# Dots against the normed rows in SBUF, and a unit's end moved into the next unit's dots

## The diff under test

Dots read `h2`, and `fin` moves.

VectorE's dots take `h2` in SBUF as their second operand; the step `hp` and the copy into PSUM go. The transposes that make `h2` become a step of their own (`rows2`), behind the norm; for units 4 and 9 it goes to the head of a later list of the plan. The step `fin` of unit u-1 goes into unit u: behind the fourth of its `u` steps (two rows each), and ahead of all of them in units 4 and 5. `h2` has two buffers; the write of one waits until the dots of the unit before last are done.

```diff
@@ def joined(p, t):
-    return [...] + [(("norm", p, a, 1), 10) for a in tiles]
+    return [...] + [(("norm", p, a, 1), 8) for a in tiles] \
+        + [(("rows2", p, t), 2)]
@@ def plan():
-            out += [("hp", u)] + steps
-        else:
-            out.append(("hp", u))
-        out += spread(rest, beside_u.get(u, []), dense.get(u, 1.0))
+        steps = steps + spread(rest, beside_u.get(u, []), dense.get(u, 1.0))
+        if u:
+            ahead_of_end = 0 if u in (U0[2] - 1, U0[2]) else [i for i, step in enumerate(steps) if step[0] == "u"][3] + 1
+            steps.insert(ahead_of_end, ("fin", u - 1))
+        out += steps
         out.append(("gelu", u))
         out += spread([(("v", u, c), 1) for c in range(NCV)], beside_v[u], dense.get(u, 1.0))
-        out.append(("fin", u))
-    return out + [("y", NU - 1)]
+    return out + [("fin", NU - 1), ("y", NU - 1)]
@@ TensorE
-                if which:
-                    copied()
-                    for i in range(2):
-                        transposes([normed_home(p, t)[:, 4 * i + c, :] for c in range(4)])
+            def normed_rows(k, p, t):
+                pe.wait_ge(C["te"], after(("norm", p, t, 1), "te"))
+                for i in range(2):
+                    transposes([normed_home(p, t)[:, 4 * i + c, :] for c in range(4)])
@@ ScalarE
-            def normed_rows(k, u):
-                ...
-                    copy(acc[:, cols], h2[:, u % 2, cols]).then_inc(C["hp"], 1)
+            def normed_rows(k, p, t):
+                n, u = before(k, "tp"), U0[p] + t
+                if u >= 2:
+                    act.wait_ge(C["gu"], H * TOPK * (u - 1))
+                for i in range(2):
+                    copy(h2[:, u % 2, 512 * i:512 * (i + 1)].rearrange("p (c t) -> p c t", t=P), got_t(n + i))\
+                        .then_inc(C["te"], 1)
@@ VectorE, dots
-                    dve.wait_ge(C["hp"], 2 * (u + 1))
+                    dve.wait_ge(C["te"], after(("rows2", p, u - U0[p]), "te"))
...
-                    v.tensor_tensor_reduce(rows, rows, acc[:, :], 1.0, 0.0, ALU.mult, ALU.add, dot[:, n:n + 1])\
+                    v.tensor_tensor_reduce(rows, rows, h2[:, u % 2, :], 1.0, 0.0, ALU.mult, ALU.add, dot[:, n:n + 1])\
```

More of the change, by code:

```diff
@@ L127, in joined @@
     tiles = served(p, t)
-    return [(("outp", p, t, i), 5 * len(tiles)) for i in range(N_OUT // WCH)] + [(("norm", p, a, 1), 10) for a in tiles]
+    return [(("outp", p, t, i), 5 * len(tiles)) for i in range(N_OUT // WCH)] + [(("norm", p, a, 1), 8) for a in tiles] \
+        + [(("rows2", p, t), 2)]
 def searched(p, t):
@@ L196, in plan @@
                 1: queries(1, 1)[-1:] + spread_pairs(choice(1, 1), spread_pairs(modulations(1, 0, N_ADA // 2), attention(1, 2))),
-                2: spread_pairs(choice(1, 2), norms(2, 0) + projections(2, 0, 0, 20)) + projections(2, 0, 20)
+                2: [(("rows2", 1, 3), 2)] + spread_pairs(choice(1, 2), norms(2, 0) + projections(2, 0, 0, 20)) + projections(2, 0, 20)
                 + scans(2, 0, 1),
@@ L201, in plan @@
                 5: keys_values(3)[6:] + spread_pairs(attention(3, 0), outputs(3)) + [(("keys", 3), 0)] + queries(3, 0),
-                6: queries(3, 1)[-1:] + spread_pairs(choice(3, 1), attention(3, 2)), 7: searched(3, 2) + choice(3, 2),
+                6: queries(3, 1)[-1:] + spread_pairs(choice(3, 1), attention(3, 2)), 7: [(("rows2", 3, 3), 2)] + searched(3, 2) + choice(3, 2),
                 8: [(("score", 3, 3), 6)] + choice(3, 3),
@@ L207, in plan @@
         out += alone(ahead.get(u, []))
-        rest = [(("u", u, c), 1) for c in range(NCU)]
+        rest, steps = [(("u", u, c), 1) for c in range(NCU)], []
         if u in entry:
             steps, rest = chosen_and_read(*entry[u])
-            out += [("hp", u)] + steps
-        else:
-            out.append(("hp", u))
-        out += spread(rest, beside_u.get(u, []), dense.get(u, 1.0))
+        steps = steps + spread(rest, beside_u.get(u, []), dense.get(u, 1.0))
[3 more added lines that the diff above has]
+        out += steps
         out.append(("gelu", u))
         out += spread([(("v", u, c), 1) for c in range(NCV)], beside_v[u], dense.get(u, 1.0))
-        out.append(("fin", u))
-    return out + [("y", NU - 1)]
+    return out + [("fin", NU - 1), ("y", NU - 1)]
 PLAN = plan()
@@ L247, in raises @@
     if name == "norm":
-        n = 4 if a[2] else 2
-        return {"ms": 1, "rt": 1, "xn": 1, "tp": n, "te": n}
+        return {"ms": 1, "rt": 1, "xn": 1, "tp": 2, "te": 2}
+    if name == "rows2":
+        return {"tp": 2, "te": 2}
     if name == "inp":
@@ L297, in raises @@
         return {"tk": 1, "ge": 1, "ix": 1, "tp": 1, "te": 1}
-    if name == "hp":
-        return {"hp": 2}
     if name == "u":
@@ L546, in build @@
             "xh",
-            "hp",
             "y",
@@ L984, in _ @@
             pe.wait_ge(s_zero, 2)
-            do = {"norm": norm, "inp": project, "hg": recurrence, "hgo": from_state, "latT": latents_T, "kn": keys_T,
+            do = {"norm": norm, "rows2": normed_rows, "inp": project, "hg": recurrence, "hgo": from_state, "latT": latents_T, "kn": keys_T,
                   "va": values, "q": queries, "sc": scores, "pv": head, "outp": output, "wq": peer_queries, "score": sub_key_scores,
@@ L1240, in _ @@
                   "kn": keys_T, "va": values, "q": queries, "sc": scores, "pv": head, "outp": output,
-                  "wq": peer_queries, "score": sub_key_scores, "soft": soft, "hp": normed_rows, "gelu": gelu, "v": sum_v,
+                  "wq": peer_queries, "score": sub_key_scores, "soft": soft, "rows2": normed_rows, "gelu": gelu, "v": sum_v,
                   "fin": finish, "y": result}
@@ L1541, in dots @@
             def dots(k, u, c):
+                p = max(q for q in range(4) if U0[q] <= u)
                 if c == 0:
-                    dve.wait_ge(C["hp"], 2 * (u + 1))
+                    dve.wait_ge(C["te"], after(("rows2", p, u - U0[p]), "te"))
                 for i in range(CU):
```

## The computation

```python
def peer(h, w_q, sub_keys, u, v):              # for each block of 128 tokens
    ...
    ue = u[idx]                                # idx: 128 tokens x 8 heads x 16
    act = jax.nn.gelu(jnp.einsum('td,thkd->thk', xb, ue).astype(jnp.float32), approximate=False)
    ve = v[idx]
    return jnp.einsum('thk,thkd->td', (gate * act).astype(xb.dtype), ve)
...
h2 = rmsnorm(x, P['norm_ffn'][l]) * (1 + scale2) + shift2
x = x + gate2 * peer(h2, P['peer_wq'][l], P['peer_keys'][l], P['peer_u'][l], P['peer_v'][l])
```

## The kernel as it stood

| | |
|---|---|
| median of 3 runs | 4718.09 us (4703.0 to 4728.67) |
| profiled execution, its own time | 4721.87 us |
| its span in the trace | 4720.1 us |
| mean granted TensorE clock | 0.74 |
| busy: PE, DVE, POOL, ACT | 60%, 61%, 52%, 13% |
| gathers (q0, software_dynamic) | 1342.34 MB of 1586.38 MB; 72.9% of 16 DMA engines' span |
| HBM | 335 GB/s over the span |

### One profiled run, no edit

One profiled execution on the slowest core, in us unless ns is written; L12 is line 12 of the kernel. 1 busy time (PEld: TensorE's weight loads), 2 busy tenths in 40 slices (PEclk: granted clock), 3 DMA queues, 4 the chain that ended last, 5 costly groups with the idle time before them and its releaser, 6 DMA issues. The chain is left out here.

```text
span 4720.1 us, 51245 instructions
## 1 busy us (share of the span) xinstructions
PE 2830.3 (60%) x18894; PEld 1796.3 (38%) x18894; DVE 2880.6 (61%) x7112; ACT 606.2 (13%) x1305; POOL 2435.0 (52%) x2565
## 2 busy tenths in 40 slices
PE   6668767774477777417496753784367657216135
PEld 5554744363334664214174353252342444000000
DVE  1329684239745773886876569216965852984850
ACT  2211112211111111110111110211011100000000
POOL 0015345114465455764666744444457666677775
PEclk9678867775787688758697885786688579556556
DMA  6459668357999999999999987797889999999999
GB/s 228 136 187 346 262 208 298 121 201 287 359 402 395 377 359 414 396 417 364 361 411 384 392 343 271 278 351 279 314 352 412 368 383 391 366 420 419 405 420 368
DMA packets 440728, 1586.38 MB, mean 336 GB/s; under 512 B 54560, under 2 KB 56992, under 8 KB 438688
## 3 DMA queue, kind: packets, MB, share of 16 engines
q0 software_dynamic: 368640, 1342.34, 72.9%
q1 hardware_dynamic: 71840, 240.76, 13.8%
HBM read 1579.47 MB, written 3.44 MB: 335 GB/s over the span
## 5 line engine op out<-in xcount | busy, mean ns | idle before, releaser
L670 POOL DMA_INDIRECT ring<-in_peer_u,eidx x1280 | 1208.3, 944 | 1456.5 <-DVE dot L1548 679.1
L670 POOL DMA_INDIRECT ring<-in_peer_v,eidxT x1280 | 1226.4, 958 | 806.1 <-PE acc L964 444.7
L1548 DVE CUSTOM_DVE_ANT_0 ring<-ring,acc 128x1024 f32<-128x1024 f32 x1280 | 1505.1, 1217 | 139.4 <-DMA ring<-in_peer_u,eidx 124.2
L964 PE MATMUL acc<-ring,wz 128*32 128x512 f32 x5120 | 846.7, 757 | 376.9 <-DMA ring<-in_peer_v,eidxT 363.8
L964 PEld LDWEIGHTS acc<-ring,wz 128*32 128x32 f32 x5120 | 135.8, 121 | 866.0 <-issue 812.6
L917 PE MATMUL pp<-hT,wring 128*128 128x128 f32 x2560 | 322.1, 286 | 48.1 <-DMA wring<-in_w_q 46.6
L917 PEld LDWEIGHTS pp<-hT,wring 128*128 128x128 f32 x2560 | 306.8, 199 | 83.5 <-DMA wring<-in_w_q 56.2
L754 PE MATMUL pp<-wring,hT 128*128 128x128 f32 (+1 forms) x2240 | 279.5, 289 | 34.3 <-DMA wring<-in_w_in_tail 19.2
L754 PEld LDWEIGHTS pp<-wring,hT 128*128 128x128 f32 x2240 | 273.7, 205 | 52.2 <-DMA wring<-in_w_in_tail 20.5
L712 PE MATMUL tb<-ident,gl 128*128 128x128 f32 x10 | 4.6, 460 | 423.6 <-DVE gl L1555 423.6
L748 PE MATMUL pp<-hT,wring 128*128 128x128 f32 (+2 forms) x960 | 231.4, 403 | 20.0 <-DMA wring<-in_w_in 11.3
(11 more groups left out here) (207 smaller groups left out, 3617.7 us busy)
## 6 DMA issues: line engine op xcount, KB each, us to landing
wring<-in_w_q SPq DMA_DIRECT2D x128, 512.0 KB, 6.6
wring<-in_w_in SPq DMA_DIRECT2D x125, 512.0 KB, 6.6
wring<-in_w_ada SPq DMA_DIRECT2D x96, 512.0 KB, 5.4
wring<-in_w_out SPq DMA_DIRECT2D x64, 512.0 KB, 6.7
ring<-in_peer_u,eidx POOLq DMA_INDIRECT x1280
ring<-in_peer_v,eidxT POOLq DMA_INDIRECT x1280
wkvb<-in_keys SPq DMA_DIRECT2D x5, 1024.0 KB, 7.6
wqb<-in_wqb SPq DMA_DIRECT2D x4, 1152.0 KB, 11.4
```

Source lines behind the costliest of these rows:

```text
L670: pool.indirect_dma_start(ring[:, n % GR, :], None, A[table], bass.IndirectOffsetOnAxis(ap=rows, axis=0),).then_inc(s_g[n % GR], 16)
L964: ins = nc.tensor.matmul(acc[32 * q:32 * q + 32, half * 512:(half + 1) * 512], wz[:, at:at + 32], row[:, half * 512:(half + 1) * 512], sta ...
L1548: v.tensor_tensor_reduce(rows, rows, acc[:, :], 1.0, 0.0, ALU.mult, ALU.add, dot[:, n:n + 1])\
```

## Measured

The kernel now needs 2.1% more time.

The changed kernel takes 4817.53 us (median of 10 runs, 4795.02 to 4829.32) against 4718.18 us before: a ratio of 1.0206, 95% interval [1.0185, 1.0228], 99 us more. The profiled execution has a span of 4808.6 us, 88.5 more than the one of before, at the same mean clock (0.737 and 0.74).

The account below looks back on a forecast made before the run. The prediction took the kernel to be bound by the pitch at which GpSimd issues row gathers. It summed 4718 + 196 (held gathers) - 41 (unit boundaries) = 4873 us, and predicted 4870 us, between 4740 and 5080, slower at 0.85.

Parts of the forecast that it names:

- GpSimd's pitch of 1.24 us is the bound for some 785 gathers, and what stretches such a gather is lost.: Gathers for dots: about 785 of 1280 wait for nothing but GpSimd itself, every 1.24 us; any stretch is lost time.
- A VectorE instruction with two SBUF operands holds up a gather.: Gathers begun inside a VectorE instruction with both operands in SBUF: 1.52 us instead of 0.94, 0.58 more.
- 0.25 us for each of 785 gathers, 196 us, because the engines partly fall into step.: Gathers begun inside SBUF dots: an estimated loss of 0.25 us each, 196 us, against 455 us if all were held fully.
- Without the stalls at the units' ends, up to nine times 4.6 us or 41 us are saved.: Nine unit boundaries: GpSimd's 4.61 us idle while the next unit's first dot waited would go, saving at most 41 us.

## Looking back

### Why the forecast of slower was right, and its terms were not

The main cause: the dots now read both operands in SBUF, and a gather that GpSimd starts during such a dot is held until the dot ends (536 of the 619 gathers that started 0.03 to 1.05 us behind a dot's start). With the second operand moved to SBUF, and the unit's end where it was, the kernel took 4813.6 us, as much as the whole change (4817.5), and the mean `u` gather 1235 ns against 944 before. With the unit's end moved and 1188 of 1280 dots reading PSUM it took 4712.9 us, as much as before (4718.2 and, beside the later runs, 4719.5). In that kernel none of 880 gathers that started during a dot on PSUM took more than 0.96 us, and 41 of 65 that started during a dot on SBUF took more than 1.05. So one half of the change costs some 95 us and the other gives nothing that can be measured.

- *GpSimd's pitch of 1.24 us is the bound for some 785 gathers, and what stretches such a gather is lost.* Half right. The gathers for dots took 400 us more, but their idle time shrank by 267 us. In the first unit 112 of 128 gathers had followed at the pitch, and the others had waited for 154 us in all; there the gathers took 49 us more and the unit's stretch of `u` gathers grew by 6.5 us. In the last unit 127 had followed at the pitch, and 26 us more made its stretch 22 us longer. So a gather at the pitch can be one of a burst with a wait behind it, and then a longer burst shortens the wait. The count was rough too: over the whole kernel 1050 of 1280 gathers followed at the pitch, 730 of them with the wait called "issue" and 315 with a dot named as what released them.
- *A VectorE instruction with two SBUF operands holds up a gather.* Right. It was read from the norm's sum of squares, during which one gather took 1.52 us and not 0.94. The rule that the traces give is sharper: the gather ends about 0.8 us behind the end of the instruction that it met. That fits the norm, whose instruction ended at 1218.19 us and the gather at 1218.99, and the dots (536 of the 559 gathers over 1.05 us end 0.79 to 0.83 us behind the end of a dot). The Trainium skill, "SBUF — State Buffer", section "Who interferes with whom", says that a VectorE instruction with two SBUF inputs contends with a GpSimd instruction that reads SBUF, and that one with at most one SBUF input does not, outside the modes in which VectorE uses two ports. The traces agree for the dots: 538 of 935 gathers that started during one took more than 1.05 us after the change, and none of 953 before. Two SBUF operands may not be the only way to a hold: before the change, a gather also ended 0.81 us behind the norm's multiplication, which has one SBUF tile of 128x1024 as its input (0.75 us), and took 1.11 us. That it is the gather's read of its row numbers that has to wait is argued from this and was not shown.
- *0.25 us for each of 785 gathers, 196 us, because the engines partly fall into step.* This is the term that was mis-sized: with the operand in SBUF and the end in its old place the kernel lost 94 us (4813.6 against 4719.5 for the kernel before, run beside it), half of it. A gather was held by 0.31 us on average (1257 against 944 ns), more than was taken, and over all 1280; but only about a quarter of the 400 us reached the time. The engines do partly fall into step, and in two ways. Where rows arrive one by one, as in the eight dots ahead of the last moved end, dots are about 1.24 us apart, gathers start close to a dot's start, and take 0.94 us. Where rows have piled up, dots are 1.14 us apart; a gather that was let go at a dot's end wants its next turn about 1.24 us later, just behind the start of the next dot but one, so it is held over a whole dot, and GpSimd issues one gather in 2.29 us until the ring of landed rows is dry. Making VectorE wait between dots (1.27 us apart) removed 191 of the 202 gathers of over 1.9 us and 30 us of the time, though it made the row of dots longer.
- *Without the stalls at the units' ends, up to nine times 4.6 us or 41 us are saved.* Not borne out in the time. The stall of 4.61 us ahead of the last unit did go, and so did those of 4.41 and 4.37 us at the same place in the fourth and the eighth, though in the fourth as much idle time came up later (51.0 us in all before, 51.5 after). In the fifth and the sixth, where the end stays in front, 11.94 and 5.59 us stood where 10.20 and 6.42 had. But with the dots in SBUF the moved end changed the time from 4813.6 to 4817.5, and with most dots in PSUM from 4718 to 4713, inside the intervals. In the latter the 50 us of idle time that GpSimd saved stood against 36 us that its `u` gathers took longer, with 92 dots left in SBUF. With all dots in SBUF, moving the end saved 21 us of GpSimd's idle time, and its gathers took 25 us longer. The number of gathers over 1.9 us was the same (200 and 202); those over 1.05 us rose from 504 to 559. Why the moved end adds holds was not tested; the last unit's timeline shows rows piling up during the 3.5 us of the end, and held gathers right behind it.

The sum was 4718 + 196 - 41 = 4873; measured, it is 4718 + about 95 + about 4 = 4817. Both terms were taken too large, with opposite signs, so the errors of about 100 and 45 us partly cancelled: that the forecast came within 56 us is in part luck.

What stays open: how much the moved end would give if no dot at all read SBUF. That needs another PSUM tile for the normed rows beside `acc`, and was not tried.

### What to carry to other kernels

Before moving an operand of a VectorE loop from PSUM to SBUF, see what GpSimd issues beside it: look in the trace for a gather that starts during a VectorE instruction with two SBUF operands, and compare its duration with its neighbours'. If the loop has to read SBUF, compare its step with the issuing engine's pitch; here dots 1.27 us apart, a little over the pitch of 1.24 us, gave a faster kernel than dots 1.14 us apart. And price a hold only where the stretched engine had no idle time to give up: here a quarter of the 400 us that gathers took longer reached the time.

### What the runs showed that was not expected

A loop of dots with a step of 1.14 us beside gathers with a pitch of 1.24 us can lock into one gather for two dots (2.29 us), while with a wait that made the step 1.27 us there was one for one; adding that wait to each of 1280 dots made the kernel 30 us faster (4817.5 to 4787.0). In the other direction the hold is small: the 71 longest dots of the changed kernel, each with a gather's start at most 0.04 us from its own, took 1.25 to 1.30 us where others take 1.22, so VectorE lost under 0.1 us where GpSimd lost up to 1.05.
